# Token selection split in two: dense tokens first, the rest in parts inside the dense loop

## What was changed

`peer_select` and `peer_hybrid` become one function, `peer_experts`. The dense tokens' two tiles are selected first and their gates are built. The queries and scores of the other tokens are computed beside that: the first half of their queries between the heads of the dense selection, the second half inside the build. Their selection is cut into 16 parts per head, which stand in blocks of the dense loop, ahead of the gathers of that head; GpSimd's share of it is done by VectorE there. Fetched rows run head by head instead of tile by tile and start in block 3. Two eighths of the gate matrices stay on the chip instead of four. Buffers are shared: the row buffers hold query weights and keys until the gathers begin. The diff, cut to its core:

```diff
+def norm_transposed(nc, name, x_dram, gain_cols, hT, ident, cols=None):
+    cols = cols or [t0 for t0, m in TILES]
...
+STOK = NTOK - DTOK
+COL_OF = [0, P, STOK, STOK + P, GTILES * P]
+SROWS = [0, 1, PACK]
+UNITS = [(r, h) for h in range(PH) for r in range(GTILES + h % 2)]
 NSET = TOPK * len(UNITS)
...
-QBLK = NBLK // 2
-NQ = QBLK // QI
+NQ = 2
+NLATE = NBLK // QI - NQ
+NPART = 16
+SB0 = 3
+GATE0 = DTILES + 2
+PX0 = GATE0 + NGB
...
+    total, n = NSET + LAG, NBLK - SB0
+    return range((b - SB0) * total // n, (b - SB0 + 1) * total // n) if b >= SB0 else range(0)
+def first_set(h):
+    return TOPK * UNITS.index((0, h))
+def parts_at():
+    at, last = {}, -1
+    for h in range(PH):
+        if h == 0:
+            lo, hi = 0, SB0 - 1
+        else:
+            hi = [b for b in range(NBLK) if first_set(h) - 10 in steps_of(b)][0]
+            lo = max(last + 1, hi - NPART + 1)
+        for p in range(NPART):
+            at.setdefault(lo + (hi - lo + 1) * p // NPART, []).append((h, p))
+        last = hi
+    return at
...
+        rows = ph.sb("rows", [P, 2 * NSLOT, D])
...
+        ug, vg = rows[:, 0:NSLOT, :], rows[:, NSLOT:2 * NSLOT, :]
+        wt1 = rows[:, 0:PH, :].rearrange("p h (k n) -> p h k n", k=KD)
...
+        late = px[:, 0:2, :].rearrange("p a d -> p (a d)")[:, 0:2 * NLATE * QI * TG].rearrange(
+            "p (g q i t) -> p g q i t", g=2, q=NLATE, i=QI)
+        ohj = dv[:, 0, :].rearrange("p (s n) -> p s n", s=OHR)
+        ohi = dv[:, 1, :].rearrange("p (s n) -> p s n", s=OHR)
...
+                for h in range(PH):
+                    for a in range(2):
+                        pool.wait_ge(hit_done, 2 * h + a + 1)
+                        pool.tensor_tensor(hit[:, a, 0:2, :, :], hit[:, a, 0:2, :, :],
+                                           bc(itopf[:, h % 2, 0:2, a, None, :], [P, 2, TOPK, TOPK]), ALU.mult
+                                           ).then_inc(look_done, 1)
+                pool.wait_ge(scs_done, 2 * PH)
                 for n in range(NSET + LAG):
                     if n < NSET:
+                        if n % TOPK == 0 and UNITS[n // TOPK][0] == 0:
+                            pool.wait_ge(idx_done, UNITS[n // TOPK][1] + 1)
                         if n >= NSLOT:
...
+                sp.wait_ge(oh_used, NGB)
+                rows_v(0)
+                sp.wait_ge(scs_done, 2 * PH)
+                sp.wait_ge(oh_made, 1)
...
                 for b in range(NBLK):
-                    if QI <= b < QBLK + 4 and b % QI < 4:
-                        gates_late(b // QI - 1, b % QI)
+                    if b >= QI and b % QI < 4 and b // QI + 1 < NBLK // QI:
+                        gates_late(b // QI + 1, b % QI)
...
+                def dense_finish(h):
+                    for a in range(2):
+                        dve.wait_ge(look_done, 2 * h + a + 1)
+                        found(3, 2, a, h)
+                    gate_values(3, 2, h, h)
+                def dense_select(h):
+                    def s(i, c):
+                        return s_sb[:, h % 2, i, c, :]
+                    dve.wait_ge(sd_done, h + 1)
+                    first_tops(2, s)
+                    first_places(range(2), s).then_inc(sd_used, 1)
+                    dve.wait_ge(sd_used, h + 1)
+                    second_tops(2)
+                    sums(2)
+                    second_places(2, h % 2)
+                    best_first(2)
+                    best_places(2)
+                    best_second(2)
+                    if h:
+                        dense_finish(h - 1)
+                    offsets(2)
+                    rank_parts(2)
+                    ranks(2)
+                    for a in range(2):
+                        hits(2, a).then_inc(hit_done, 1)
+                def sparse_part(h, p):
+                    nt = GTILES + h % 2
+                    def s(i, c):
+                        return s_sp[:, c, h, i, :] if i < GTILES else s_pk[:, c, h // 2, :]
+                    if p == 0:
+                        if h == 0:
+                            dve.wait_ge(ss_done, 2 * PH)
+                        first_tops(nt, s)
+                    elif p == 1:
+                        first_places(range(1), s)
+                    elif p == 2:
+                        first_places(range(1, nt), s).then_inc(rest_done, 1)
+                    elif p == 3:
+                        dve.wait_ge(rest_done, h + 1)
+                        second_tops(nt)
+                        sums(nt)
...
+                    elif p == 11:
+                        hits(nt, 0)
+                        own(hits(nt, 1))
+                    elif p in (12, 13):
+                        a = p - 12
+                        own(dve.tensor_tensor(hit[:, a, 0:nt, :, :], hit[:, a, 0:nt, :, :],
+                                              bc(itopf[:, 0, 0:nt, a, None, :], [P, nt, TOPK, TOPK]), ALU.mult))
+                    elif p == 14:
+                        found(0, nt, 0, h)
+                        found(0, nt, 1, h)
+                    else:
+                        gate_values(0, nt, h, PH + h)
+                        own(dve.tensor_scalar(sel[:, 0:nt, 0, h, :], sel[:, 0:nt, 0, h, :], float(N_KEYS),
+                                              float(layer * N_EXPERTS), ALU.mult, ALU.add))
+                        dve.tensor_tensor(idx[:, 0:nt, TOPK * h:TOPK * (h + 1)], sel[:, 0:nt, 0, h, :],
+                                          sel[:, 0:nt, 1, h, :], ALU.add).then_inc(idx_done, 1)
...
-                dve.tensor_scalar(iota_i[:, :], iota128, float(N_KEYS), float(layer * N_EXPERTS), ALU.mult, ALU.add
-                                  ).then_inc(iota_made, 1)
-                dve.memset(xacc[NS:P, 2, :], 0.0).then_inc(zeroed, 1)
-                dve.wait_ge(iota_made, 1)
+                for q in range(4):
+                    dve.wait_ge(kt_quad, q + 1)
+                    dve.tensor_copy(keysT[:, 4 * q:4 * q + 4, :], pt[:, q % 2, :, :]).then_inc(ke_quad, 1)
+                for h in range(PH):
+                    dense_select(h)
+                dense_finish(PH - 1)
                 dve.wait_ge(ev_done, DTILES)
                 one_hots()
+                dve.wait_ge(scs_done, 2 * PH)
+                dve.memset(xacc[NS:P, 2, :], 0.0).then_inc(zeroed, 1)
                 dve.wait_ge(zeroed, 1)
                 for b in range(NBLK):
                     product(b)
+                    for h, p in at.get(b, []):
+                        sparse_part(h, p)
                     for n in steps_of(b):
                         step(n)
...
+                def sparse_queries(v, halves):
+                    h, c = v % PH, v // PH
+                    if v >= 2 and 0 in halves:
+                        pe.wait_ge(qs_done, v - 1)
+                    for k in [4 * a + k for a in halves for k in range(4)]:
+                        w = wt1[:, h, k, :] if c else wt0[:, h % 2, k, :]
+                        last = pe.matmul(acc_s[:, v % 2, 0:STOK], w, hT[:, k, 0:STOK], start=(k == 0), stop=(k == KD - 1))
+                    if 1 in halves:
+                        last.then_inc(sq_mm, 1)
...
+                for h in range(PH):
+                    dense_queries(h)
+                    if h == 0:
+                        keys()
+                        dense_scores(0)
+                        sparse_queries(0, (0, 1))
+                    else:
+                        sparse_scores(h - 1)
+                        sparse_queries(h, (0, 1))
+                        dense_scores(h)
+                sparse_scores(PH - 1)
+                pe.wait_ge(gate_done, PH)
                 for r in range(DTILES):
-                    turn(r, P, [sel[:, GTILES + r, a, :, :].rearrange("p h k -> p (h k)") for a in range(3)])
-                for r, i in enumerate(row_of):
-                    t0, m = TILES[i]
+                    turn(r, P, [sel[:, 3 + r, a, :, :].rearrange("p h k -> p (h k)") for a in range(3)])
+                turn_rows(0)
+                for j in range(NGB):
+                    if j % 8 == 0:
+                        sparse_queries(PH + j // 8, (0,))
+                    if j % 8 == 2:
+                        sparse_queries(PH + j // 8, (1,))
+                    if j % 8 == 5:
+                        sparse_scores(PH + j // 8)
+                    build(j)
+                for r in range(3):
+                    t0, m = COL_OF[SROWS[r]], TILES[SROWS[r]][1]
                     for c in range(2):
-                        turn(DTILES + 2 * r + c, m, [hT[:, 4 * c + k, t0:t0 + m] for k in range(4)])
-                turn_rows(0)
-                build()
+                        turn(PX0 + 2 * r + c, m, [hT[:, 4 * c + k, t0:t0 + m] for k in range(4)])
+                pe.wait_ge(ss_done, 2 * PH)
+                pe.wait_ge(qd_done, 2 * PH)
                 for b in range(NBLK):
                     if b + 1 < NBLK:
                         turn_rows(b + 1)
...
-           ("gates", (P, NQ, NTG, QI * TG))]
```

(242 more changed lines are left out.)

404 lines of the change are left out of this document (114 added, 290 removed).

## The program it belongs to

```python
def block_fn(xb):
    q = (xb @ w_q).reshape(blk, PEER_HEADS, 2, PEER_HALF)
    s = jnp.einsum('thcd,hcnd->thcn', q, sub_keys).astype(jnp.float32)
    s_top, i_top = lax.top_k(s, PEER_TOPK)
    cand_s = (s_top[:, :, 0, :, None] + s_top[:, :, 1, None, :]).reshape(blk, PEER_HEADS, -1)
    cand_e = (i_top[:, :, 0, :, None] * N_KEYS + i_top[:, :, 1, None, :]).reshape(blk, PEER_HEADS, -1)
    best_s, best_pos = lax.top_k(cand_s, PEER_TOPK)
    expert = jnp.take_along_axis(cand_e, best_pos, axis=-1)
    gate = jax.nn.softmax(best_s, axis=-1)
    act = jax.nn.gelu(jnp.einsum('td,thkd->thk', xb, u[expert]).astype(jnp.float32), approximate=False)
    return jnp.einsum('thk,thkd->td', (gate * act).astype(xb.dtype), v[expert])
```

## Where the time went without the edit

| | before |
|---|---|
| median of three runs | 5416.57 us |
| profiled execution, its span | 5418.2 us |
| busy: PE, PEld, DVE, ACT, POOL | 80%, 58%, 57%, 18%, 37% |
| moved by DMA | 1109.88 MB, mean 205 GB/s |
| layer 0: first selection step on DVE to the end of selection | 946 to 1168 us |
| layer 0: one-hot vectors and gate build | 1172 to 1302 us |
| layer 0: dense loop | 1307 to 2507 us |
| layer 1: the same stages begin | 3834, 4067 and 4194 us |

### Profiler output for the unedited kernel

How to read it: one execution, slowest core, us unless ns; L and a number is a source line. 1 busy time by engine, 2 the same in 40 slices (tenths; PEclk the granted TensorE clock), 3 DMA queues, 4 the chain that set the end, 5 groups by cost and what they waited for, 6 DMA issues and landing times. The chain is left out here.

```text
span 5418.2 us, 54079 instructions
## 1 busy us (share of the span) xinstructions
PE 4347.1 (80%) x19446; PEld 3117.7 (58%) x19446; DVE 3108.2 (57%) x6781; ACT 968.4 (18%) x1968; POOL 1981.3 (37%) x1564
## 2 busy tenths in 40 slices
PE   6976688929888888886886999856928988888887
PEld 5464456726556555554564888735726655555554
DVE  1325621887676677775119333253698666767775
ACT  1113200124111111111013222110105111111111
POOL 0001410221666666661004333120120666666663
PEclk9987688969999999998797898657969999999999
DMA  2321032124999999995110000112203999999998
GB/s 89 87 73 33 1 99 82 40 66 152 400 409 409 409 409 409 409 407 198 47 61 8 1 1 1 22 41 84 70 14 109 379 409 409 409 409 409 409 409 312
DMA packets 426412, 1109.88 MB, mean 205 GB/s; under 512 B 71421, under 2 KB 178654, under 8 KB 425687
## 3 DMA queue, kind: packets, MB, share of 16 engines
q0 software_dynamic: 184320, 671.17, 31.2%
q1 hardware_dynamic: 241830, 435.31, 22.8%
HBM read 1062.95 MB, written 46.08 MB: 205 GB/s over the span
## 5 line engine op out<-in xcount | busy, mean ns | idle before, releaser
L627 POOL DMA_INDIRECT gg_ug<-in_peer_u,g_idx x320 | 401.0, 1253 | 378.6 <-DVE gg_act_in L733 308.6
L627 POOL DMA_INDIRECT fg_ug<-in_peer_u,f_idx x320 | 395.4, 1236 | 385.6 <-DVE fg_act_in L733 314.5
L870 PE MATMUL gg_hid<-g_hT,gg_uT 128*128 128x256 f32 x2048 | 487.0, 394 | 0.0
L870 PE MATMUL fg_hid<-f_hT,fg_uT 128*128 128x256 f32 x2048 | 484.6, 392 | 0.0
L879 PE MATMUL fg_out<-fg_dv,fg_gl 128*128 128x512 f32 x1024 | 467.6, 600 | 19.5 <-DVE fg_gl L721 19.4
L879 PE MATMUL gg_out<-gg_dv,gg_gl 128*128 128x512 f32 x1024 | 464.9, 597 | 18.0 <-DVE gg_gl L721 18.0
L751 DVE SCALAR_TENSOR_TENSOR gg_xacc<-gg_vg,gg_wgt,gg_xacc 128x1024 f32<-128x1024 f32 x320 | 411.9, 1287 | 98.8 <-DMA gg_vg<-in_peer_v,g_idx 91.1
L751 DVE SCALAR_TENSOR_TENSOR fg_xacc<-fg_vg,fg_wgt,fg_xacc 128x1024 f32<-128x1024 f32 x320 | 411.9, 1287 | 95.6 <-DMA fg_vg<-in_peer_v,f_idx 85.7
L733 DVE CUSTOM_DVE_ANT_0 gg_ug<-gg_ug,gg_px 128x1024 f32<-128x1024 f32 x320 | 391.1, 1225 | 78.7 <-DMA gg_ug<-in_peer_u,g_idx 78.0
L733 DVE CUSTOM_DVE_ANT_0 fg_ug<-fg_ug,fg_px 128x1024 f32<-128x1024 f32 x320 | 391.1, 1225 | 67.6 <-DMA fg_ug<-in_peer_u,f_idx 66.9
L870 PEld LDWEIGHTS gg_hid<-g_hT,gg_uT 128*128 128x128 f32 x2048 | 397.5, 199 | 53.3 <-issue 0.5
(11 more groups left out here) (586 smaller groups left out, 7175.1 us busy)
## 6 DMA issues: line engine op xcount, KB each, us to landing
fg_du<-in_peer_u SPq DMA_DIRECT2D x128, 512.0 KB, 9.0
fg_dv<-in_peer_v SPq DMA_DIRECT2D x128, 512.0 KB, 6.8
gg_du<-in_peer_u SPq DMA_DIRECT2D x128, 512.0 KB, 9.0
gg_dv<-in_peer_v SPq DMA_DIRECT2D x128, 512.0 KB, 6.8
awg_wt<-in_mix_w_out SPq DMA_DIRECT2D x4, 2048.0 KB, 8.6
fs_wt<-in_peer_w_q SPq DMA_DIRECT2D x8, 1024.0 KB, 5.5
scratch_gates<-fg_late SPq DMA_DIRECT2D x32, 256.0 KB, 2.6
fg_gates<-scratch_gates SPq DMA_DIRECT2D x16, 512.0 KB, 9.0
```

The costliest lines, as they stand in the source:

```text
L627: pool.indirect_dma_start(out=ug[:, n % NSLOT, :], out_offset=None, in_=u_rows, in_offset=bass.IndirectOffsetOnAxis(ap=index(n), axis=0)). ...
L870: last = pe.matmul(hid[:, b % 2, 0:DTOK], uT[:, b % 2, k, :], hT[:, k, DT0:DT0 + DTOK], start=(k == 0), stop=(k == KD - 1))
```

## On the chip

The kernel now needs 3.3% less time.

The changed kernel takes 5235.18 us (median of four runs, 5228.97 to 5241.73) against 5416.61 us before; the ratio of the times is 0.9668, 95% interval 0.9655 to 0.9682. That is 181 us less.

A forecast was written before the change was run, and what follows sets the result against it. VectorE was taken to bound selection and gate build, DMA transfers at 405 GB/s the dense loop. Per layer -105 + 15 + 30 + 10 = -50 us, twice, gave 5315 us from 5416.61, range 5240 to 5390.

The forecast's parts named there:

- -50 us a layer: Forecast sum per feed-forward layer: -105 selection, +15 build and token rows, +30 loop start and gates, +10 late rows; counted twice.
- Selection of the dense tokens alone: Selection stage before the build: 16 tile-heads instead of 36, about 117 us instead of 222; 105 us go per layer.
- Build of the gate matrices: Gate-matrix build: about 36 us of TensorE work moves into it while VectorE is nearly full; 10 us added per layer.
- Turning token rows after the build: Between build and dense loop: token rows turned after the build add 5 us per layer.
- Three blocks without fetched rows, late start and two more eighths of the gates: Dense loop: three blocks and start cost about 20 us, 4.2 MB more gates through memory 10 us; 30 in all.
- late requests for rows: Dense loop: selection parts mostly fit VectorE's idle time; 10 us added per layer for rows asked for late.
- the late start: Dense loop: fetched rows start three blocks late without prefetch during the build; about 20 us per layer.
- The rival that would have made the kernel slower: Dense loop: delayed row buffers empty the DMA, all 150 us added in both layers, about 5600 us; chance of slower 0.10.
- 45 us of fixed cost: Selection moved into the loop, 20 tile-heads: 45 us fixed, beside 90 by tile and 15 for products GpSimd made.
- The 150 us: Forecast VectorE time of the selection moved into the dense loop, per layer; 1.2 us a block.

## Looking back

### Why the prediction had the direction right and the size too small

The main cause of the gain: the selection of the fetched tokens, 20 of 36 tile-heads (a tile-head is one token tile for one head), left a stage in which almost nothing else ran and went into a loop that is set by transfers, where VectorE had idle time. With the same selection work put back into one stretch ahead of the fetched rows the kernel took 5491.8 us, 257 us more than with the work spread over the loop and slower than the 5416.6 us before. With three quarters of that work left out of the loop it took 5237.0 us, the same as the 5235.2 us with all of it. And the loop goes by its bytes: without 12.6 MB of gate reads a layer its two loops were 29.9 and 28.4 us shorter.

The forecast was 5315 us, 5240 at the lowest; the time is 5235.2 us. It summed -50 us a layer; the trace has -97 and -93. The mechanism was right, the transfers set the loop and the selection fits beside them; terms of the sum were not. Term by term, for layers 0 and 1:

- *Selection of the dense tokens alone, 105 us less.* Right in its size: from VectorE's first selection instruction to the first one-hot vector, layer 0 went from 225.7 us (946.1 to 1171.8) to 117.5 (930.5 to 1048.0), 108 less; layer 1 has 109 less. What the sum left out is the start. From the last step of the norm to that first instruction layer 0 took 32.6 us and now takes 19.9, 13 less; layer 1 has 16 less. In layer 0 some 8 of them are the first queries, 256 columns wide and not 576, for which TensorE took 17.6 us and now takes 9.9; the turned keys, the first scores and an earlier start make up the rest.
- *Build of the gate matrices, 10 us more, for the TensorE work moved into it.* This step failed: the build became 8 and 9 us shorter. In the trace before, ScalarE stood 11.6 us once for the first store of gates in layer 0, which waited behind six gathers and other loads; in the changed kernel the gathers come after the build. With nothing but the gathers of the old kernel held back until the build was done, its build took 119.7 and 121.7 us instead of 128.2 and 129.1; the changed kernel has 120.3 and 120.1. The added queries cost little: VectorE waited for TensorE 3.4 us in all in the build, though TensorE was busy 118 of 121 us.
- *Turning token rows after the build, 5 us.* It took 9 us more; a wait of 3.4 us for the last gate stores, whose buffer is used again, is in it.
- *Three blocks without fetched rows, late start and two more eighths of the gates, 30 us; late requests for rows, 10 us.* The loop became 22 and 32 us longer, not 40. About ten of that are the two eighths, 4.2 MB, by the 30 us that 12.6 MB of gate reads take. The 10 us for late requests were too many: without three quarters of the selection in the loop the loops were 1.0 and 5.0 us shorter. Some 11 and 17 us are left for the late start, for which the forecast had 20; it was not measured by itself.
- *The rival that would have made the kernel slower: the parts delay the freeing of row buffers, and the transfers run dry.* It is a real mechanism, and the short parts avoid most of it: with a head's selection in one piece the longest wait for a free row buffer went from 3.4 to 24.5 us, the transfers from 409 to 384 GB/s, and the kernel took 5353.9 us, 119 more.

So the mis-sized terms are the build (+10 forecast, -8 and -9 measured), the earlier start of the selection (not in the sum, -13 and -16) and the late requests (+10 forecast, 1 and 5 measured for three quarters of the parts). They add up to about 40 us in each layer, of the 47 and 43 missed. The mixer between the layers gave 15 us back in the profiled execution.

One sum inside the forecast does not come out: it gave the selection in the loop 45 us of fixed cost, but 8 heads at its 4.5 us are 36. The 150 us would then be 141, near the 144 us that this work took in one stretch; the 10 us added for the loop do not hang on it.

### What to carry to other kernels

Ask of a stage which resource ends it, and look for work of another engine that can wait: here VectorE work that took 144 us a layer in one stretch went into a loop held at 409 GB/s, and leaving out three quarters of it made the loops only 1 and 5 us shorter. Cut such work into short parts: in pieces of a whole head it cost 7.9 us a head more. And look at what an early prefetch stands in front of: six gathers sent off early made the next stage 7 to 9 us longer, and held back they cost the loop nothing to be seen (one trace of each).

### What the runs showed of the hardware

Gathers started by GpSimd delayed a store started by SyncE. With six gathers and other loads ahead of it, the first store of gates in layer 0 of the old kernel took 14.9 us to land, where the median store took 2.6; with the gathers held back the longest took 7.9 us. The Trainium skill ("DMA: Bandwidth & Descriptors", section "Issuing engines are not separate DMA queues") states that DMAs started by the scalar, sync or gpsimd engine run in the end on the same 16 DMA engines and interleave; the 14.9 and 7.9 us agree with it. The loop's 409 GB/s, held over 600 us with gathers and plain loads mixed, lies a little under the 425 GB/s that the same page of the Trainium skill (section "Bandwidth") has for a transfer of 16 MB.

The recurrence of the mixer between the two layers, whose code the change does not touch, ran at another granted clock. Its stretch in the trace of before, then after, then with the loop's selection made for two of eight heads only:

```profile
2985.80:3434.50 448.70, 420.56 (x3070) 388.81 (x3071) 160.56 (x242) 110.32 (x200) 162.47 (x128) 0.90 0.00 1
```
```profile
2887.70:3348.10 460.40, 432.76 (x3069) 400.69 (x3070) 159.55 (x242) 110.48 (x200) 162.46 (x127) 0.87 0.00 1
```
```profile
2884.60:3345.00 460.40, 432.75 (x3069) 400.70 (x3070) 159.37 (x242) 110.50 (x200) 162.43 (x128) 0.87 0.00 1
```

At a mean granted clock of 0.87 instead of 0.90 of full speed, between the levels of 1.2 and 2.4 GHz, it took 460.4 instead of 448.7 us. The old kernel with its gathers held back has 448.6 us at 0.90 again. The new one has 460.4 at 0.87 also with a head's selection in one piece, and 457.1 at 0.87 without the gate reads, so it isn't chance of one run. What in the new feed-forward layer sets this was not tried and stays open.
